# Low parts of the last token quarter moved between the third quarter's sums on VectorE

**Trace summary.** One profiled execution on the slowest core, in us unless ns is written; L12 is line 12 of the kernel. 1 busy time (PEld: TensorE's weight loads), 2 busy tenths in 40 slices (PEclk: granted clock), 3 DMA queues, 4 the chain that ended last, 5 costly groups with the idle time before them and its releaser, 6 DMA issues.

```text
span 2843.4 us, 41151 instructions
## 1 busy us (share of the span) xinstructions
PE 2799.8 (98%) x16454; PEld 2295.6 (81%) x16454; DVE 1748.7 (61%) x2801; ACT 1147.4 (40%) x1681; POOL 1368.2 (48%) x690
## 2 busy tenths in 40 slices
PE   8999999999999999999999999999999999999998
PEld 7877888888888877777887888888888788888886
DVE  8848685555468776555536665532455766648776
ACT  4334354443443334433445554433233533433331
POOL 3544359977768662111211111122223799847774
PEclk9999999999999999999999999999999999999999
DMA  6351303333255322112111111125330244453441
GB/s 220 95 159 52 109 16 105 107 109 106 101 179 183 105 76 83 52 53 67 46 39 54 61 60 60 60 73 197 111 146 23 78 152 163 155 216 120 155 153 70
DMA packets 114318, 296.09 MB, mean 104 GB/s; under 512 B 14544, under 2 KB 23168, under 8 KB 114112
## 3 DMA queue, kind: packets, MB, share of 16 engines
q1 hardware_dynamic: 114128, 293.46, 30.3%
HBM read 216.61 MB, written 76.81 MB: 103 GB/s over the span
## 4 chain that ended last, share of the span: by engine, by line
PE 89%; DVE 5%; POOL 2%; issue 1%; ACT 1%; DMA 1%; SPq 0%; DVEq 0%; ACTq 0%; POOLq 0%
PE PS L525 30%; PE PS L968 24%; PE PS L1127 4%; PE PS L1126 4%; PE PS L1125 4%; PE PS L574 3%; PE PS L576 3%; PE PS L575 3%; PE PS L1249 1%; PE PS L1279 1%; PE PS L1382 1%; PE PS L1145 1%; PE PS L1147 1%; PE PS L1146 1%; PE PS L864 1%
## 5 line engine op out<-in xcount | busy, mean ns | idle before, releaser
L3295 POOL TENSOR_TENSOR WL<-WR,WH 128x1024 fp32r<-128x1024 f32 x236 | 585.1, 2483 | 1129.4 <-ACT WH L1517 1129.3
L1517 ACT ACTIVATE WH<-WR 128x1024 fp32r<-128x1024 f32 x237 | 248.8, 1054 | 283.3 <-POOL WR L3335 141.5
L525 PE MATMUL PS<-XH,WH 128*128 128x512 f32 x1040 | 340.1, 408 | 8.9 <-DVE XL L2309 8.9
L525 PE MATMUL PS<-XH,WL 128*128 128x512 f32 x1040 | 322.3, 391 | 1.9 <-issue 1.9
L525 PE MATMUL PS<-XL,WH 128*128 128x512 f32 x1040 | 324.0, 393 | 0.0
L968 PE MATMUL PS<-XH,WH 128*128 128x512 f32 x624 | 244.2, 391 | 5.0 <-DVE XL L2638 5.0
L968 PE MATMUL PS<-XL,WH 128*128 128x512 f32 x624 | 243.5, 390 | 0.0
L968 PE MATMUL PS<-XH,WL 128*128 128x512 f32 x624 | 243.4, 390 | 0.0
L525 PEld LDWEIGHTS PS<-XH,WL 128*128 128x128 f32 x1040 | 195.9, 188 | 45.8 <-issue 2.4
L2853 DVE TENSOR_TENSOR XF<-XF,PS 128x512 f32<-128x512 f32 x280 | 186.0, 681 | 73.4 <-PE PS L1127 72.8
L525 PEld LDWEIGHTS PS<-XL,WH 128*128 128x128 f32 x1040 | 196.1, 189 | 43.0
(11 more groups left out here) (416 smaller groups left out, 5905.2 us busy)
## 6 DMA issues: line engine op xcount, KB each, us to landing
WR<-in_weights SPq DMA_DIRECT2D x201, 512.0 KB, 3.4
HR<-hsum SPq DMA_DIRECT2D x70, 512.0 KB, 3.7
hsum<-CT SPq DMA_DIRECT2D x40, 512.0 KB, 3.1
DW<-in_weights SPq DMA_DIRECT2D x40, 512.0 KB, 6.3
hsum<-CT SPq DMA_DIRECT2D x40, 256.0 KB, 2.4
gates<-EG SPq DMA_DIRECT2D x18, 512.0 KB, 5.0
EI<-gates SPq DMA_DIRECT2D x18, 512.0 KB, 4.9
hbuf<-CT SPq DMA_DIRECT2D x14, 512.0 KB, 3.1
```

What stands on the lines that cost most here:

```text
L525: last = e.matmul(PS[:, u.b + h, :], w, x[:, k, 512 * h:512 * h + 512], start=k == 0 and w is w1 and x is xh, stop=k == nk - 1 and w is w2)
L1517: e.activation(WH[:, v % NSPL, :], raw_at(r), ACT.Copy).then_inc(w_hi, 1)
L3295: e.tensor_tensor(WL[:, v % NSPL, :], raw_at(r), WH[:, v % NSPL, :].bitcast(F), ALU.subtract).then_inc(w_lo, 1)
```

**Timings so far.**

- time, median of 3 runs: 2848.24 us (2846.29 to 2849.63)
- span of the profiled execution: 2843.4 us
- TensorE matmuls busy: 2799.8 us, 98%
- VectorE busy: 1748.7 us, 61%
- ScalarE busy: 1147.4 us, 40%
- GpSimd busy: 1368.2 us, 48%
- chain that ended last: TensorE 89%, VectorE 5%, GpSimd 2%

**Computes.**

```python
# block 1
x = layer_norm(DEEPNORM_ALPHA * x + mix, ln1_g[l], ln1_b[l])
ug = x @ w_up                                  # 1024 -> 2 * 2816
a, g = ug[..., :D_FF], ug[..., D_FF:]
a = sum(conv_w[i] * a_pad[:, i:i + seq_len] for i in range(CONV_W)) + conv_b
ffn = (jax.nn.silu(a) * g) @ w_down
x = layer_norm(DEEPNORM_ALPHA * x + ffn, ln2_g[l], ln2_b[l])
# block 2
x = layer_norm_2(ALPHA * x + mix, ln1_w[l], ln1_b[l])
hmid = jnp.square(jax.nn.relu(x @ w_up[l]))    # 1024 -> 4096
x = layer_norm_2(ALPHA * x + hmid @ w_down[l], ln2_w[l], ln2_b[l])
```

**Change tried.** Helpers take the place of the tail of `dve_turn_rows`. For p = 3 the lower low part is issued ahead of the third sum of p = 2, and the upper low part ahead of its fourth sum; `row_count` follows the new order of the counter `x_lo`. The second sum now also waits for the first one's signal.

```diff
--- before.py
+++ after.py
@@ -944,15 +944,20 @@
         lower, upper, early, late = slice(4, 8), slice(0, 4), slice(0, 512), slice(512, 1024)
         upper_late = (TH[4], TH[3])
         pair_at = {}
+        LATER = ((2, 0), (2, 1), (3, 0), (2, 2), (3, 1), (2, 3), (3, 2), (3, 3))
         COMBINED = ((2, 0), (1, 0), (2, 1), (1, 1), (4, 0), (4, 1), (3, 0), (3, 1))
 
         def high_count(f, k):
 
             return 8 + 16 * f + k + 1
 
+        def quarter(p):
+
+            return slice(256 * (p % 2), 256 * (p % 2) + 256)
+
         def row_count(f, p, h):
 
-            return 8 + 20 * f + (2 * p if p < 2 else 4 * p - 4) + h + 1
+            return 8 + 20 * f + (2 * p + h if p < 2 else 4 + LATER.index((p, h))) + 1
 
         def low_count(f, n, d):
 
@@ -2632,22 +2637,57 @@
                     e.tensor_tensor(XL[:, 4 * h:4 * h + 4, w], TR[(1, 4)[h]][:, :, c], XH[:, 4 * h:4 * h + 4, w].bitcast(F),
                                     ALU.subtract).then_inc(x_lo, 1)
                 return
-            d = p - 2
-            r1, r2, r3, r4 = (TR[n][:, :, c] for n in (1, 2, 3, 4))
-            e.wait_ge(x_hi, high_count(f, 2 * p))
-            e.tensor_tensor(XL[:, lower, w], r2, XH[:, lower, w].bitcast(F), ALU.subtract).then_inc(x_lo, 1)
+            dve_lower_low(e, f, p)
             if between:
                 between()
+            dve_upper_low(e, f, p)
+
+        def dve_lower_low(e, f, p):
+
+            w = slice(256 * p, 256 * p + 256)
+            e.wait_ge(x_hi, high_count(f, 2 * p))
+            e.tensor_tensor(XL[:, lower, w], TR[2][:, :, quarter(p)], XH[:, lower, w].bitcast(F), ALU.subtract).then_inc(x_lo, 1)
+
+        def dve_upper_low(e, f, p):
+
+            c = quarter(p)
             e.wait_ge(x_hi, high_count(f, 2 * p + 1))
-            e.tensor_tensor(upper_late[1][:, :, c], r3, upper_late[0][:, :, c].bitcast(F), ALU.subtract).then_inc(x_lo, 1)
-            e.wait_ge(x_lo, row_count(f, 1, 1))
+            e.tensor_tensor(upper_late[1][:, :, c], TR[3][:, :, c], upper_late[0][:, :, c].bitcast(F), ALU.subtract).then_inc(x_lo, 1)
+
+        def dve_first_sums(e, f, p):
+
+            r1, r2, r3 = (TR[n][:, :, quarter(p)] for n in (1, 2, 3))
+            e.wait_ge(x_lo, max(row_count(f, 1, 1), row_count(f, p, 1)))
             e.tensor_tensor(r1, r3, r1, ALU.subtract).then_inc(dve, cv.up())
-            e.wait_ge(x_lo, row_count(f, p, 1))
+            e.wait_ge(dve, cv.n)
             e.tensor_tensor(r3, r2, r3, ALU.subtract).then_inc(dve, cv.up())
-            e.wait_ge(dve, cv.n)
+            first_sums[f, p] = cv.n
+
+        def dve_third_sum(e, f, p):
+
+            r1, r2 = (TR[n][:, :, quarter(p)] for n in (1, 2))
+            e.wait_ge(x_lo, row_count(f, p, 0))
+            e.wait_ge(dve, first_sums[f, p])
             e.tensor_tensor(r2, r2, r1, ALU.subtract).then_inc(x_lo, 1)
+
+        def dve_last_sum(e, f, p):
+
+            r2, r4 = (TR[n][:, :, quarter(p)] for n in (2, 4))
             e.wait_ge(x_lo, row_count(f, p, 2))
             e.tensor_tensor(r4, r4, r2, ALU.subtract).then_inc(x_lo, 1)
+
+        def dve_turn_later(e, f):
+
+            dve_first_sums(e, f, 2)
+            dve_lower_low(e, f, 3)
+            dve_third_sum(e, f, 2)
+            dve_upper_low(e, f, 3)
+            dve_last_sum(e, f, 2)
+            dve_first_sums(e, f, 3)
+            dve_third_sum(e, f, 3)
+            dve_last_sum(e, f, 3)
+
+        first_sums = {}
 
         def dve_combined(e, f, n, d):
             c = slice(256 * d, 256 * d + 256)
@@ -2714,7 +2754,7 @@
                 if i % 2:
                     dve_norm(e, name, i // 2, lots[name + "o1", 7] if i == 7 else None)
             dve_turn_rows(e, name, 2, lambda: [dve_gain(e, name, t) for t in (6, 7)])
-            dve_turn_rows(e, name, 3)
+            dve_turn_later(e, ("x1", "x3").index(name))
 
         def dve_gain(e, name, t):
             e.wait_ge(ln_sc, ln_of[name] + t + 1)
```

**Estimate beforehand.** The prediction took TensorE, busy 98% of the span, to bound the kernel. Of 4.4 us gained over both openings it counted 3 us as kept: 2848.24 - 3.0 = 2845.2 us, range 2842.6 to 2848.6.

**Outcome.** New time over old: 1.0015, so close to no change.

| | before | after |
|---|---|---|
| median | 2847.49 us (14 runs, 2844.53 to 2849.94) | 2851.25 us (14 runs, 2849.40 to 2854.31) |
| span of the profiled execution | 2843.4 us | 2849.6 us |
| VectorE busy | 1748.7 us | 1756.1 us |

The ratio is 1.0015, with a 95% interval of 1.0008 to 1.0021: the kernel became slower by about 4 us, between 2 and 6 us.

A forecast was written before the change was run, and what follows sets the result against it.

The forecast's parts named there:

- TensorE's start: First product on the last token quarter, both feed-forward openings: begins 2.2 us earlier each, 4.4 us over both, then meets GpSimd's slab.
- The upper low part: VectorE's upper low part of the last token quarter: comes near 2222.7, before TensorE's 2.7 us product ends.
- VectorE's chain to the end of the sums: VectorE in the second opening: total work unchanged, the last quarter's sums still end near 2228.6.
- two thirds of the 4.4 us: Both openings: about 3 us kept; the second opening's 2.2 us return as waiting if the 0.8 us wait lies there.
- the likely case: Whole kernel: 3 us kept, giving 2845.2 us; chance of a time within 0.2% was 0.89.
- The way to a slower kernel: GpSimd cuts of about 2.2 us slip ahead of VectorE's combined low parts: 2850.5 us; chance of slower 0.03.

**Why the prediction was wrong.**

**TensorE's start was forecast rightly.** The prediction had TensorE begin its first product on the last token quarter 2.2 us earlier in each opening, stopped then by GpSimd's weight slab. TensorE's idle time there fell from 2.5 to 0.4 us in each opening, and it is the slab that ended the rest. The upper low part came in time, as forecast.

**VectorE's chain to the end of the sums was forecast rightly.** It was said to end where it had; its first combined low part starts 0.2 us later.

**The step that failed is that two thirds of the 4.4 us would be kept.** The second sum of the first pair of weight tiles is the VectorE addition that frees the bank for TensorE's last product of that pair; VectorE makes it behind its last four combined low parts (those of the sums and differences of activation blocks). The prediction saw that VectorE might be the limit there, and took that for the second opening only, where 0.8 us of waiting already stood; the first was counted as having room. It had 1.5 us: the sum ended at 427.76 us and TensorE's product began at 429.28. That was too little. TensorE now began 2.1 us earlier, and the half-clock stretch that had followed its wait in that trace was gone too (its first product had taken 4.44 us, at full clock 2.7). It asked for the sum 3.7 us earlier. With one more wait on ScalarE, which held a GpSimd cut back so that VectorE's last four combined low parts took 6.8 us in both openings, TensorE with its early start still waited 2.3 us for the second sum in the first opening and 0.9 us in the second: 3.2 us in place of 0.8. Had the four kept their old 9.0 us in the second opening, it would be some 5.4 us (an estimate, 3.2 plus the 2.2 between 6.8 and 9.0). That is 4.6 us more than before and takes back the whole gain of 4.2 us.

**The main cause of the slower time was left out of the likely case.** TensorE's early start releases other engines. It lets ScalarE make four high parts without its former wait of 2.49 us in the first opening and 0.90 us in the second, then cut a weight slab, which releases GpSimd's cut and the work behind it. GpSimd's operations so reach VectorE's last four low parts 0.44 us after their start in place of 3.04 and 1.46 us. The two engines take turns, a low part of 1.21 us takes up to 3.43 us, and the four take 10.1 us in each opening in place of 6.8 and 9.0: 3.3 and 1.1 us more, 4.4 us in all. The second sum is late, and TensorE waits 5.57 and 4.21 us for it, 9.8 us in place of 0.8. By the estimate above, the change would have been worth about nothing without these collisions; they make it a loss. Against the 4.2 us that were gained, all this leaves TensorE idle 4.8 us more, and the kernel was measured 4 us slower (2 to 6).

The runs bear this out from both sides. With VectorE's new order kept and TensorE's start alone put back, the wait on the second sum was gone, the four took 6.8 us, and the kernel took 2846.95 us, as the kernel before (ratio 1.0003, 0.9994 to 1.0012). With both left as before and only GpSimd's cuts released earlier, the four took 10.1 us in the first opening, TensorE waited 3.27 us, and the ratio was 1.0012 (1.0003 to 1.0021); there a full clock behind TensorE's first wait had a part in the 3.27 us, and the second opening showed no such wait. With the new order and early start, and the second cut held back, the waits on the second sum fell to 3.2 us, but the next pair's slabs were late by 1.1 and 2.5 us, and the ratio was 1.0009 (1.0000 to 1.0018); the same hold in the kernel before gave 1.0006 (0.9997 to 1.0015). That pair of runs does not show in the time what the collisions cost; the trace of the first one shows it in the waits.

The idle time of TensorE in the two openings goes with the measured times, though each trace is one execution only:

| kernel | idle in the two openings | against the kernel before | median against the kernel before |
|---|---|---|---|
| before | 5.8 us | | |
| the change | 10.6 us | +4.8 us | +3.8 us |
| the change, TensorE's start put back | 5.2 us | -0.6 us | +1.3 us |
| the change, a cut held back | 8.6 us | +2.8 us | +3.2 us |
| before, the same cut held back | 7.8 us | +2.0 us | +1.5 us |
| before, cuts released earlier | 8.3 us | +2.5 us | +2.8 us |

**The way to a slower kernel was named, and came near.** The prediction had GpSimd's cuts slip ahead of VectorE's combined low parts and a time of 2850.5 us; 2851.25 us was measured. But it put this down to the added wait between the first two sums and the shifted order, which moved VectorE by 0.2 us only. The trigger was the early TensorE itself, that is, the gain. So this case was no unlikely accident beside the gain but tied to it, and the upper end of the range, 2848.6 us, was too low. That its number came near is luck as far as its trigger goes; the collision between GpSimd's cuts and the combined low parts is what it had right.

On the turns between the two engines, the Trainium skill, page "SBUF — State Buffer", section "Who interferes with whom", says that a VectorE instruction with two SBUF inputs contends with a GpSimd instruction that reads SBUF, and calls the port pair that they share an exclusive lock. The trace agrees: 3.43 us is one such operation of 1.2 us behind what was left of one GpSimd cut (from 419.79 to 422.14 us, about 2.3 us). VectorE's sums with an operand in PSUM are not stretched: L2825 and L2827 took 0.69 us each at 2254.44 and 2255.17, while a GpSimd cut ran from 2253.44 to 2255.84.

**What to carry to other kernels.**

When an early start of the bottleneck engine is the aim, look for what its signals release on the helper engines, and follow the helper that has the next deadline: a wait that vanishes at one product can come back larger at the next bank that is to be freed. Before counting a wait as gained, find the slack of the next thing that the same helper delivers; here VectorE's second sum had 1.5 us in the first opening, where the profile showed no wait, and TensorE came 3.7 us sooner (2.1 us of its earlier start, the rest of a half-clock stretch that was gone). Operations with two SBUF operands on VectorE and on GpSimd should be counted as one queue when they fall into the same few microseconds: here the moment at which GpSimd's arrived (0.4, 1.5 or 3 us behind VectorE's first) decided how many got in between.

**What the runs showed of the hardware that was not expected.**

**Half-clock stretches behind short waits, in some places and not in others.** Before the change, the 2.48 us of idle time in the first opening were followed by matmuls at half clock, and the 2.48 us of the second were not. The stretches of 2.8 us behind those two waits in the kernel before (us, PE busy and count, PEld, DVE, ACT, POOL, granted clock, DMA share, GB/s):

```profile
405.80:408.60 2.80, 2.80 (x7) 2.22 (x8) 2.80 (x3) 0.00 (x0) 0.00 (x0) 0.52 0.16 63
...
2222.50:2225.30 2.80, 2.75 (x12) 2.29 (x13) 2.80 (x3) 0.00 (x0) 0.00 (x0) 1.00 0.18 67
```

And the twelve matmuls behind the new waits on the second sum, after (the count of 13 takes in the end of a neighbour):

```profile
431.92:436.40 4.48, 4.48 (x13) 3.57 (x13) 2.66 (x3) 3.00 (x5) 0.67 (x1) 0.61 0.43 144
2248.84:2254.13 5.29, 5.29 (x13) 4.13 (x13) 2.91 (x3) 3.23 (x5) 2.67 (x3) 0.50 0.84 297
```

0.50 is 1.2 GHz and 1.00 is 2.4 GHz. The twelve matmuls of the second opening took 2.85 us at full clock before (2245.40 to 2248.25) and 5.29 us after, which costs 2.4 us on top of the wait. In the first opening such a stretch only moved: the first product took 4.44 us before (405.80 to 410.24), and the pair's last one 4.48 us after. The Trainium skill, page "TensorE: Matmul & The Clock Gate", section "What's actually happening", calls the throttled state the default that activity releases. The rows here are in keeping with that, with idle time ahead of each of these stretches.

**The half clock also moves the other engines.** The four profiled executions in which TensorE starts late (the kernel before, and the three runs with the old start) have eight waits of about 2.5 us. Behind five of them the granted clock fell (0.60 to 0.67 over some 4.4 us), and ScalarE then waited 2.25 to 2.54 us for TensorE; behind three it stayed at 1.00, and ScalarE waited 0.90 us. The kernel before had one of each, which is why GpSimd's first cut came 3.04 us behind VectorE in its first opening and 1.46 us in its second, and the four low parts took 6.8 and 9.0 us. So up to 2.2 of the 3.3 us by which the four grew in the first opening go with the clock of that one trace. In the four openings with the early start there was no such wait, and the clock stayed at 1.00.

**This is also why one trace is a poor measure of a difference of 4 us.** The kernel before had a stretch at a granted clock of 0.83 from 1350 to 1360 us, with no change there, where the kernel after ran at 1.00 throughout; the gap between the two traces shrank from 4.2 us at 1351 us to 2.2 us at 1447 us, which fits such a stretch but is not shown to be it alone. How much of the measured 4 us is waiting and how much is half clock, in a typical execution, stays open.
